# Twenty of 24 modulation column groups moved from an opening TensorE phase to GpSimd inside two later stages, with one weight region kept over all phases

## The edit

`phase_mod` keeps four of the 24 groups: shift and scale of layer 0's mixer. The other twenty are computed in halves of 256 columns: GpSimd multiplies rows of `ada_w` by the activated vector's element of each partition and adds them into an accumulator (128 x 256 f32), and TensorE then sums over the partitions with the accumulator as stationary and a column of ones. 24 halves, each for the batch element and for the context, lie in `phaseM0`, in slots some 9.5 units apart; 16 halves, for the batch element alone, lie in the scan pass, one in every second slot. A region `R1` of 40 KB per partition stays allocated through all phases; `ab_w_in` is loaded into it in `phase_mod`, later `w_out` and 12 of 22 blocks of `ffn_wd` near the end of `phaseM0` and of `phaseF`, half of `cd_w_in` near the end of the first `phaseC`, and the Fourier input in layer 1's output pass. To make room, several scratch buffers are dropped or made single.

```diff
 def phase_mod(K):
...
+            for i in range(3):
+                e.dma_start(out=aw[i][:, :, :], in_=awv[:, :, i * 512:(i + 1) * 512]).then_inc(*s_aw[i].dma())
...
-            for i in range(24):
-                l, cb = divmod(i, 12)
-                if i >= 3:
-                    e.wait_ge(*s_mm.at(i - 2))
-                e.dma_start(out=aw[i % 3][:, :, :], in_=awv[l][:, :, cb * 512:(cb + 1) * 512]).then_inc(*s_aw[i % 3].dma())
...
+            e.wait_ge(*s_mm.at(1))
+            e.dma_start(out=aw[0][:, :, :], in_=awv[:, :, 1536:2048]).then_inc(*s_aw[0].dma())
...
         def gpsimd(e):
...
+            for kc in range(KC):
+                e.dma_start(out=K.R1[:, kc * 2560:(kc + 1) * 2560], in_=K.inp["ab_w_in"][kc * 128:(kc + 1) * 128, :]).then_inc(*K.s_win[kc].dma())
...
+class PoolMod:
+    def __init__(self, K, p, halves, nj):
+        self.K, self.halves, self.nj = K, halves, nj
+        self.aw, self.t, self.acc = p.bufs(2, [128, 2, 256], F32), p.buf([128, 256], F32), p.bufs(nj, [128, 256], F32)
...
+    def load(self, e, g):
+        hb, q = divmod(g, 4)
+        l, c0 = self.halves[hb]
+        if g >= 2:
+            e.wait_ge(*self.s_mu.at(self.done(g - 2)))
+        e.dma_start(out=self.aw[g % 2][:, :, :], in_=self.K.inp["ada_w"][l].rearrange("(kc p) n -> p kc n", p=128)[:, 2 * q:2 * q + 2, c0:c0 + 256]).then_inc(*self.s_aw[g % 2].dma())
...
+    def step(self, e, g, free):
+        K, nj, hb, q = self.K, self.nj, g // 4, g % 4
+        e.wait_ge(*self.s_aw[g % 2].landed(g // 2 + 1))
+        n = self.done(g) - (3 if q == 0 else 4) * nj
+        for kk in range(2):
+            for j in range(nj):
+                if n:
+                    e.wait_ge(*self.s_mu.at(n))
+                if q == 0 and kk == 0:
+                    if j == 0 and free is not None:
+                        e.wait_ge(*free)
+                    e.tensor_scalar(out=self.acc[j][:, :], in0=self.aw[g % 2][:, kk, :], scalar1=K.csil[:, 0, j:j + 1], scalar2=None,
+                                    op0=ALU.mult).then_inc(*self.s_mu.up())
+                    n += 1
+                else:
+                    e.tensor_scalar(out=self.t[:, :], in0=self.aw[g % 2][:, kk, :], scalar1=K.csil[:, 2 * q + kk, j:j + 1], scalar2=None,
+                                    op0=ALU.mult).then_inc(*self.s_mu.up())
+                    e.wait_ge(*self.s_mu.at(n + 1))
+                    e.tensor_tensor(out=self.acc[j][:, :], in0=self.acc[j][:, :], in1=self.t[:, :], op=ALU.add).then_inc(*self.s_mu.up())
+                    n += 2
+
+    def sums(self, e, ps, hb):
+        e.wait_ge(*self.s_mu.at(self.done(4 * hb + 3)))
+        for c in range(2):
+            for j in range(self.nj):
+                r = e.matmul(ps[:, 2 * c + j:2 * c + j + 1], lhsT=self.acc[j][:, c * 128:(c + 1) * 128], rhs=self.K.one_f[:, :], start=True, stop=True)
+        return r
...
 def m0_slots():
...
+        if k is not None and k >= 40 and (2 * (k - 40)) % 19 < 2 and (2 * (k - 40)) // 19 < 24:
+            hb = (2 * (k - 40)) // 19
+            items.append(("MD", hb))
...
 def phaseM0(K):
...
             edge_tables(range(16))
-            for n in range(32):
-                l, m, kc = n // 16, n // 8 % 2, n % 8
-                e.wait_ge(*s_qk.at(36 + 6 * n))
-                e.dma_start(out=K.WGb[l][m][kc * 128:(kc + 1) * 128, :], ...)
+            pm.load(e, 0)
+            pm.load(e, 1)
+            for g in range(96):
+                hb = g // 4
+                pm.step(e, g, s_mm.at(info["MD", hb - 1][1]) if hb else None)
+                if g + 2 < 96:
+                    pm.load(e, g + 2)
+                if g % 3 == 0:
+                    n = g // 3
+                    l, m, kc = n // 16, n // 8 % 2, n % 8
+                    e.dma_start(out=K.WGb[l][m][kc * 128:(kc + 1) * 128, :], ...)
+            e.wait_ge(*s_mm.at(info["U", 8, 3][1]))
+            load_mixer_weights(K, e, 0)
             edge_tables(range(16, 32))
...
 def phaseC(K, l):
...
         def gpsimd(e):
-            for kc in range(KC):
-                e.dma_start(out=wout[:, kc, :], in_=wv[:, kc, :]).then_inc(*s_wo[kc].dma())
-            for jj in range(NJ):
-                e.dma_start(out=wdr[:, jj, :], in_=wdv[:, jj, :]).then_inc(*s_wd[jj].dma())
+            for jj in range(0, NJ - 12, 2):
+                e.dma_start(out=wdb[:, jj:jj + 2, :], in_=wdv[:, jj + 12:jj + 14, :]).then_inc(*s_wd.dma())
+            if not last:
+                cdv = K.inp["cd_w_in"].rearrange("(kc p) n -> p kc n", p=128)
+                e.dma_start(out=K.wa[:, :, :], in_=cdv[:, :, 2048:2080]).then_inc(*K.s_wa.dma())
+                e.wait_ge(*s_om.at(OP[nt - 1, 2 * nbk[nt - 1] - 1] + 1))
+                for kc in range(KC):
+                    e.dma_start(out=wout[:, kc, :], in_=cdv[:, kc, 512:1536]).then_inc(*K.s_wq.dma())
...
 def phaseL_scan(K):
...
+        items = [("MD", (s - 3) // 2)] if s >= 3 and s % 2 else []
...
             for kc in range(KC):
-                e.dma_start(out=win[:, kc, :], in_=wv[:, kc, :]).then_inc(*s_w[kc].dma())
+                e.dma_start(out=wfg[:, kc, 0:512], in_=wv[:, kc, 0:512]).then_inc(*s_wf[kc].dma())
+                e.dma_start(out=wfg[:, kc, 512:1024], in_=wv[:, kc, 1536:2048]).then_inc(*s_wf[kc].dma())
...
+                for g in (2 * s, 2 * s + 1):
+                    if g < 64:
+                        pm.step(e, g, s_mm.at(info["MD", g // 4 - 1][0] + 1) if g >= 4 else None)
+                        if g + 2 < 64:
+                            pm.load(e, g + 2)
...
 def phaseF(K):
...
+            e.wait_ge(*s_mm.at(ends[1]))
+            load_mixer_weights(K, e, 1)
```

More of the change, by code:

```diff
@@ L93, in phase_consts, with wout_view, wd_view, load_mixer_weights @@
     K.mods = [{k: mk("%s%d" % (k, l), [128, 8, 2], F32) for k in ("Am", "Bm", "Af", "Bf")} for l in range(2)]
+def wout_view(K):
+    return K.R1[:, 0:8192].rearrange("p (k n) -> p k n", k=8)
+def wd_view(K):
+    return K.R1[:, 8192:20480].rearrange("p (j n) -> p j n", j=12)
+def load_mixer_weights(K, e, l):
+    wv = K.inp["ab_w_out" if l == 0 else "cd_w_out"].rearrange("(kc p) n -> p kc n", p=128)
+    wdv = K.inp["ffn_wd"][l].rearrange("(j p) n -> p j n", p=128)
+    for kc in range(KC):
+        e.dma_start(out=wout_view(K)[:, kc, :], in_=wv[:, kc, :]).then_inc(*K.s_wo[l].dma())
+    for j in range(0, 12, 3):
+        e.dma_start(out=wd_view(K)[:, j:j + 3, :], in_=wdv[:, j:j + 3, :]).then_inc(*K.s_wd[l].dma())
 def phase_mod(K):
@@ L98, in phase_mod @@
     with Phase(K) as p:
-        csil = p.buf([128, 8, 2], F32)
         aw = p.bufs(3, [128, 8, 512], F32)
-        modrow, brow = p.buf([2, 6144], F32), p.bufs(2, [2, 6144], F32)
-        mod = p.buf([128, 48, 2], F32)
-        nw = p.bufs(4, [128, 8], F32)
+        modrow = p.buf([2, 2048], F32)
         s_id, s_idb, s_cs, s_aw = p.sem("id"), p.sem("idb", True), p.sem("cs"), p.ring("aw", 3)
         s_sm, s_silu, s_ms = p.ring("sm", 6), p.sem("silu"), p.sem("memset")
-        s_mm, s_row, s_tr, s_add, s_use, s_mr = (p.sem(n) for n in ("mm", "row", "tr", "add", "use", "mr"))
@@ L107, in phase_mod @@
-        awv = [K.inp["ada_w"][l].rearrange("(kc p) n -> p kc n", p=128) for l in range(2)]
+        s_mm, s_row, s_tr, s_add, s_use = (p.sem(n) for n in ("mm", "row", "tr", "add", "use"))
+        awv = K.inp["ada_w"][0].rearrange("(kc p) n -> p kc n", p=128)
         mp = bank(K, 7)
         def sync(e):
-            e.dma_start(out=csil[:, :, :], in_=K.inp["csT"]).then_inc(*s_cs.dma())
+            e.dma_start(out=K.csil[:, :, :], in_=K.inp["csT"]).then_inc(*s_cs.dma())
+            for i in range(3):
+                e.dma_start(out=aw[i][:, :, :], in_=awv[:, :, i * 512:(i + 1) * 512]).then_inc(*s_aw[i].dma())
@@ L129, in gpsimd @@
+            e.dma_start(out=aw[0][:, :, :], in_=awv[:, :, 1536:2048]).then_inc(*s_aw[0].dma())
+            for i in range(6):
+                e.wait_ge(*s_sm[i].landed(1))
         def gpsimd(e):
@@ L137, in tensor @@
             e.wait_ge(*s_silu.at(1))
+            for cb in range(4):
+                e.wait_ge(*s_aw[cb % 3].landed(cb // 3 + 1))
+                acc(e, bank(K, cb)[0:2, 0:512], [K.csil[:, kc, :] for kc in range(KC)], [aw[cb % 3][:, kc, :] for kc in range(KC)]).then_inc(*s_mm.up())
             e.wait_ge(*s_id.landed(1))
[L139 to L152, removed]
+            e.wait_ge(*s_row.at(4))
@@ L154, in scalar @@
+            for j in range(16):
+                r = e.transpose(out=mp[:, 2 * j:2 * j + 2], in_=modrow[0:2, j * 128:(j + 1) * 128], identity=K.ident[0:2, 0:2])
+            r.then_inc(*s_tr.up())
         def scalar(e):
             e.wait_ge(*s_cs.landed(1))
-            e.activation(out=csil[:, :, :], in_=csil[:, :, :], func=AF.Silu).then_inc(*s_silu.up())
+            e.activation(out=K.csil[:, :, :], in_=K.csil[:, :, :], func=AF.Silu).then_inc(*s_silu.up())
         def vector(e):
[L159 to L181, removed]
@@ L182, in vector @@
-            e.wait_ge(*s_use.at(16))
```

(137 more changed lines are left out.)

146 lines of the change are left out of this document (83 added, 63 removed).

## The program it belongs to

```python
    silu_c = jax.nn.silu(c)
    silu_cc = jax.nn.silu(c_ctx)
    for i in range(DEPTH):                       # DEPTH = 2
        mod = (silu_c @ ada_w[i] + ada_b[i])[:, None, :]
        mod_c = (silu_cc @ ada_w[i] + ada_b[i])[None, None, :]
        sh_m, sc_m, g_m, sh_f, sc_f, g_f = jnp.split(mod, 6, axis=-1)
        shc_m, scc_m, gc_m, shc_f, scc_f, gc_f = jnp.split(mod_c, 6, axis=-1)
        h = modulate(rmsnorm(x, norm_mix_w[i]), sh_m, sc_m)
        hc = modulate(rmsnorm(ctx, norm_mix_w[i]), shc_m, scc_m)
        ...  # layer 0: ab_mixer (neighbourhood attention + gated chunk MLP); layer 1: cd_mixer (Fourier mix + gated linear attention)
        x = x + g_m * y
        x = x + g_f * swiglu(modulate(rmsnorm(x, norm_ffn_w[i]), sh_f, sc_f), ffn_w_gate[i], ffn_w_up[i], ffn_w_down[i])
        ...  # the same for ctx, in layer 0 only
    return rmsnorm(x, final_norm_w)
```

## Baseline

| | |
|---|---|
| time, median of 3 | 4104.95 us (4104.93 to 4107.54) |
| profiled execution | 4102.3 us |
| its span, slowest core | 4100.8 us (cores 4080.6 to 4100.8 us) |
| busy, whole span | PE 3570.2 us (87%), DVE 1724.8 (42%), ACT 1395.3 (34%), POOL 284.5 (7%) |
| 30 to 160 us (modulation) | PE 129.07 of 130 us, DMA 289 GB/s |
| 240 to 1240 us (merged stage) | PE 786.75, DVE 599.10, ACT 529.59, POOL 102.89 us, DMA 73 GB/s |
| 2420 to 2600 us (scan pass) | PE 177.42 of 180 us, DVE 88.33, ACT 105.79, POOL 40.47 us |

### Profiler output for the unedited kernel

One profiled execution on the slowest core, in us unless ns is written; L12 is line 12 of the kernel. 1 busy time (PEld: TensorE's weight loads), 2 busy tenths in 40 slices (PEclk: granted clock), 3 DMA queues, 4 the chain that ended last, 5 costly groups with the idle time before them and its releaser, 6 DMA issues. The chain is left out here.

```text
span 4100.8 us, 64794 instructions; the slowest of 8 cores (4080.6 to 4100.8 us)
## 1 busy us (share of the span) xinstructions
PE 3570.2 (87%) x21944; PEld 1819.9 (44%) x22322; DVE 1724.8 (42%) x2931; ACT 1395.3 (34%) x2551; POOL 284.5 (7%) x443
## 2 busy tenths in 40 slices
PE   8847988888738999999999859975659999999998
PEld 1224555555424444444444524444534444444443
DVE  0124666666732333333333225555633333333332
ACT  0025566665522222322222126643522222222221
POOL 0021000000030000000000012223110000000000
PEclk9969999999979999999999979987779999999999
DMA  9752233333166434544355443223384444354432
GB/s 282 234 119 78 66 66 72 67 64 47 28 143 175 141 112 125 175 133 134 96 156 152 116 101 97 95 70 107 98 205 145 140 133 118 102 165 131 136 95 80
DMA packets 554032, 492.27 MB, mean 120 GB/s; under 512 B 34666, under 2 KB 485610, under 8 KB 551532
## 3 DMA queue, kind: packets, MB, share of 16 engines
q1 hardware_dynamic: 540228, 437.21, 36.0%
q0 software_dynamic: 13488, 50.90, 7.6%
HBM read 461.24 MB, written 100.76 MB: 137 GB/s over the span
## 5 line engine op out<-in xcount | busy, mean ns | idle before, releaser
L82 PE MATMUL pb<-t 128*128 128x512 bf16 (+4 forms) x10277 | 2297.3, 379 | 221.7 <-DMA t<-cd_w_in 39.7
L82 PEld LDWEIGHTS pb<-t 128*128 128x128 bf16 (+1 forms) x10472 | 1008.7, 98 | 1404.7 <-issue 400.2
L1010 PE MATMUL pb<-t 128*128 128x512 bf16 x2849 | 626.5, 379 | 2.9
L1159 DVE TENSOR_TENSOR t<-t,pb 128x512 bf16<-128x512 f32 (+1 forms) x374 | 250.0, 672 | 793.5 <-PE pb L82 770.2
L1077 ACT ACTIVATE t<-pb 128x512 f32<-128x512 f32 (+1 forms) x374 | 217.5, 586 | 911.5 <-PE pb L82 911.0
L1100 DVE TENSOR_TENSOR t<-pb,t 128x512 f32<-128x512 f32 x264 | 182.6, 692 | 654.0 <-PE pb L1010 444.7
L1010 PEld LDWEIGHTS pb<-t 128*128 128x128 bf16 x2904 | 284.2, 98 | 342.4
L617 ACT ACTIVATE t<-pb,t 128x896 bf16<-128x896 f32 (+2 forms) x272 | 261.9, 963 | 338.2 <-DVE t L716 329.4
L1026 ACT ACTIVATE t<-t 128x1024 bf16<-128x1024 f32 x132 | 138.9, 1053 | 628.2 <-DVE t L1102 628.2
L716 DVE TENSOR_REDUCE t<-pb 128x1 f32<-128x896 f32 (+2 forms) x272 | 281.3, 1035 | 111.6 <-PE pb L503 108.0
L723 DVE COPY t<-pb 128x896 bf16<-128x896 bf16 (+2 forms) x272 | 161.2, 593 | 145.2 <-PE pb L512 103.5
(11 more groups left out here) (162 smaller groups left out, 2566.5 us busy)
## 6 DMA issues: line engine op xcount, KB each, us to landing
t<-WG SPq DMA_DIRECT2D x374, 512.0 KB, 5.1
t<-ada_w SPq DMA_DIRECT2D x24, 2048.0 KB, 11.3
t<-x SPq DMA_DIRECT2D x64, 512.0 KB, 8.2
XS<-t SPq DMA_DIRECT2D x34, 512.0 KB, 8.5
t<-MIX SPq DMA_DIRECT2D x16, 1024.0 KB, 8.3
t<-XS SPq DMA_DIRECT2D x32, 512.0 KB, 8.7
out<-t SPq DMA_DIRECT2D x32, 512.0 KB, 7.6
WG<-ffn_wg POOLq DMA_DIRECT2D x16, 704.0 KB, 7.3
```

The costliest lines, as they stand in the source:

```text
L82: r = pe.matmul(out, lhsT=ls[i], rhs=rs[i], start=(i == 0), stop=(i == n - 1))
L1010: r = e.matmul(od(i), lhsT=aT[:, jj, b * 128:(b + 1) * 128], rhs=wdr[:, jj, h * 512:(h + 1) * 512], start=(jj == 0), stop=(jj == NJ - 1))
L1159: e.tensor_tensor(out=aT[:, jj, :n], in0=sgs[g % 2][:, :n], in1=bank(K, 2 * (g % 2) + 1)[:, :n], op=ALU.mult).then_inc(*s_at.up())
```

## Forecast, written ahead of the run

TensorE was taken to set the time almost everywhere, except waits for weights at the start and phase borders. 165 + 70 + 15 - 45 - 8 - 12 = 185 us saved gave 3920 us, range 3865 to 3990.

## Measured

The kernel now needs 2.8% more time.

The kernel with the change is slower: ratio to the kernel before 1.028, 95% interval 1.026 to 1.0301. The profiled execution took 4221.43 us, with a span of 4219.9 us on its slowest core.

What follows compares the result with a forecast made beforehand.

Steps and rivals of the forecast that it cites:

- The opening: Opening phase: with four groups and ab_w_in loaded beside them, the first projection starts near 88 us, saving 165 us.
- The borders: Three later phase borders: weights now mostly there, saving 70 of 109 us of TensorE's waits.
- The entry of the Fourier phase: Start of the Fourier phase: another 15 us saved.
- GpSimd's price of a half: Merged stage: multiplication near 398 ns, addition about half of 1162 ns; a half, with waits, some 18 to 24 us.
- The room for it: Merged stage: GpSimd's slots lie 9.5 units apart, about 34 us at 1000 us for 272 units.
- The rule for a wait: Merged stage: with slots of about 34 us for a half, TensorE seldom waits for GpSimd.
- The scan: Scan, where TensorE is 99% busy: sums and single buffers cost 12 us.
- TensorE's own share: TensorE: 96 small f32 products in the merged stage and 32 in the scan, with bank turnarounds, cost 45 us.
- the last bias tables: They come after the last halves and the weight issues, costing 8 us.
- The rival named in the prediction: Merged stage: GpSimd needs some 43 us a half, 24 slots wait 9 us each, about 4130 us; slower had 0.05.
- Its second part: Rival's claim that VectorE's row maxima stretch too, with GpSimd sharing memory access with VectorE; no separate size given.

Runs made afterwards that it cites:

- run 240: Not a label: "in that run" is the changed kernel with GpSimd's arithmetic on 16 columns, 240 of 256 left out; 3986.7 and 3989.4 us, ratio to before 0.9714.

## Looking back

### Why the prediction was wrong

The prediction was 3920 us, range 3865 to 3990, with 0.94 for faster; the kernel took 4217.5 to 4222.0 us, against 4103 to 4108 before.

The main cause: GpSimd's stream got longer than the two stages it was put into, and set their length. With the width of its products and sums cut from 256 to 16 columns, and all else in place (the run with narrow arithmetic), the kernel took 3986.7 us, a span 234.7 us shorter than with the change; the merged stage went from 1157.1 to 1015.0 us and the scan from 456.0 to 359.5.

- **The opening: right.** It was to save 165 us, by four groups in place of 24 and `ab_w_in` loaded beside them. The first projection started at 96.30 us in place of 253.11, 156.8 us earlier. The early loads alone are not what did it: with the kept region and its loads, but all 24 groups in front and none on GpSimd (the run with the region alone, 4033 to 4038 us), the first projection started at 249.9 us.
- **The borders: right in size at the borders, with gains and losses beside them that were not foreseen.** 70 us were to come from weights already there. TensorE's waits at the three later borders fell from 34.4, 39.7 and 34.9 us to 11.95, 12.29 and 12.61, by 72 us. The entry of the Fourier phase was to give 15 us and gave 5.8 (its wait for `w128ri` fell from 17.6 to 11.75). Most of the 34.1 us that the output pass of layer 1 got shorter is another thing: TensorE's waits for its loads of queries and keys fell from 65.1 to 40.5 us, after the order of loads and stores on their queue was changed; this is read from the trace and not tried by itself. Against it stand two waits that weren't there: 12.2 us for `tri`, and 26.7 us at the two starts of `phaseC`, where VectorE is held for some 31 us each time by the load of the gate vectors (about 24 us to land), which before ended within the wait for weights. The last phase, which holds one of these two starts, got 9.6 us longer, with the region alone as well.
- **GpSimd's price of a half: the step that failed.** It was put at 18 to 24 us, with a multiplication at the 398 ns that a cast of that size takes and an addition at half of the 1162 ns of one of 512 columns. A half took 36.9 us. The multiplication took 947 ns, the addition 733; each pair lost about 0.3 us between its instructions (a pair repeats every 1.97 us, of which 1.64 are busy), and each of the four loads cost 0.77 us to issue and 0.56 us of wait ahead of it. 16 multiplications and 14 additions are 25.4 us; the rest is waits and issues.
- **The room for it: also too large.** A slot for a half was put at 34 us, 9.5 units at the mean of the stage, which holds the slow first units as well. With TensorE let off the wait for the halves, its sums followed each other every 31.7 us (22 slots, 299.1 to 997.6 us), 3.3 us a unit, while the stage had taken 201 us (97.7 to 299.1 us) for its first 40 units, 5 us each. It then stood at the first edge table, behind GpSimd's last half, for 147.1 us. With the change as it is, TensorE waited for GpSimd at 19 of the 24 sums.
- **The rule for a wait: incomplete.** TensorE was to wait seldom, at the sums. Even with no wait at any sum the kernel took 4207.8 us, since other work stands in the same stream: the bias tables of the last 16 units, and in every slot of the scan the sum of rotated queries and keys. Such a slot took 12.3 us on average, all of it work and gaps of GpSimd, where it took 9.2 before. The scan was to lose 12 us and lost 138.3. Of these, 96.5 went with the narrow arithmetic, some 17 stand at the end, where the pass waits for two gate vectors stored in single 4-byte elements (with narrow arithmetic TensorE waited 24.6 us there in place of 7.5; read from the trace, not tried by itself), 11.8 come with the region alone, nearly all by the load of `tri`; the 13 left are put down to the 16 sums.
- **TensorE's own share: low.** Sums with their bank turns were put at 45 us for both stages, and 8 us at the last bias tables. In the merged stage, narrow arithmetic (GpSimd no longer the pace) against the region alone is 1015.0 - 940.2 = 74.8 us. Of these, 22.7 are longer waits for the bias tables (47.3 us in place of 24.6; with the change as it is 61.9); some 52 us are left for 24 sums, 2.2 us each. How much of that is the products and how much the bank turn and the clock was not separated.
- **The rival named in the prediction** was a half of some 43 us, each slot late by 9 us (216 us in all), and 4130 us. It had the right mechanism, with prices too high: a half took 36.9 us, and GpSimd's pace cost the merged stage 1157.1 - 1015.0 = 142.1 us, 5.9 a slot. That the kernel is slower still than 4130 us comes from the scan, which it left out. Its second part, VectorE slowed by GpSimd's access to memory, does not show: the row maxima took 1033 ns on average after and 1035 before.

The Trainium skill, "GPSIMD Engine Reference", section 4.1, calls elementwise work with two inputs on GpSimd about twice as slow as on VectorE and work with one input "roughly line-rate". Its section 2.1 puts the floor for two inputs at about 2.5 cycles an element, by a shared read port, and section 1 the clock at 1.2 GHz. The runs agree for the addition, which took 733 ns for 256 columns and 232 for 16: (733 - 232) / 240 is 2.09 ns a column, 2.5 such cycles. They don't for the multiplication by a value per partition, 947 and 341 ns: (947 - 341) / 240 is 2.5 ns a column, three cycles, so it costs more a column than the addition, and here the measurement decides.

### What to carry to other kernels

Before work is moved to an idle engine, its whole stream in that stage has to be summed, with instructions of the same operation and type, the gaps between dependent ones and the issues of its DMAs, and compared with the time that the leading engine takes at its fast part, not on average; 37 us into 32 us costs the difference every time. Other work in the same stream, here tables and a sum that the leading engine needs, is delayed with it, so taking away the wait at the new result doesn't help. A change with two parts is best tried in parts: the kept weight region alone took 4033 to 4038 us, 1.7% less than before, the whole 4218 to 4222. With the arithmetic narrowed it took 3987 to 3989, which bounds what a cheaper way to do GpSimd's part could reach; in that run 240 of 256 columns are left out.

### What the runs showed of the hardware that was not expected

- GpSimd's multiplication of f32 by a value per partition took 947 ns for 256 columns and 341 ns for 16, its addition 733 and 232: by these two widths some 300 and 200 ns fixed, and 2.5 and 2.1 ns a column. A dependent instruction of its own started 0.17 us later, or with only a short gap that the profile doesn't name.
- A DMA issue took GpSimd 0.77 us and 0.56 us of wait ahead of it; 160 of them are over 200 us of its time. With all but four left out the kernel took 4050.6 us.
- Gate vectors stored element by element (four stores of 1,024 f32 values) held the SyncE queue for 21 us in the merged stage, as its row in the timeline after shows, with the next store of the attention output behind them:

```profile
866.54 21.02 SPq L252 DMA_DIRECT2D MR<-t  x4
887.65 7.27 SPq L525 DMA_DIRECT2D MIX<-t  x1
```

- Where TensorE waited for GpSimd at 19 of 24 sums (109.8 us, up to 15.0 at one), its granted clock, a mean of its two levels of 1.2 and 2.4 GHz, was 0.88 of the upper one in the merged stage after (300 to 1160 us); with narrow arithmetic it was 0.94 (300 to 1000 us). In the kernel after, the products of one sum took 1.84 us after a wait of 13.5 us, and 0.95 us where TensorE had not waited:

```profile
865.25 0.95 PE L238 MATMUL pb<-t 128*128 128x1 f32 x8
...
1128.23 1.84 PE L238 MATMUL pb<-t 128*128 128x1 f32 x8 [13.50 <-POOL t L231]
```

So part of the time lost to GpSimd is TensorE's slower work after a wait.
